# Expert mixing: one-hot rows by two tensor operations, loads on ScalarE's queue, weighing on GpSimd

## The diff under test

The one-hot rows are made by one comparison and one multiplication over four tokens, each of two tensors, in place of four operations with two scalars per partition, and a dot product may stand between the two. The loads of units and gates move from GpSimd's program into ScalarE's. GpSimd weighs the units in place of VectorE; the first is weighed ahead of the last fetches of u rows, and ScalarE rounds it ahead of the gelu of the dots. The multiplication of dots and gates comes after the second split. The first five fetches are spread over five units. The last dots come at two per unit, and the first loads one unit earlier.

```diff
-IDS_AT, TABLE_AT = 15, NK - 6
+IDS_AT, TABLE_AT = 15, NK - 7
...
-    return 20 + BATCHES + (3 * (n - AHEAD - SPREAD) + 1) // 2
+    return min(NSLOT, 20 + BATCHES + 2 * (n - AHEAD - SPREAD))
...
@@ act_program
+            if n == TABLE_AT:
+                act.wait_ge(outer, BATCHES + GR)
+                for s in range(2):
+                    act.wait_ge(saved[s], 16 * (NBLK // 2 + 1))
+                for q in range(2):
+                    load_gates(q)
+                for g in range(SLOTS):
+                    load_units(g)
         spill(NK - 1)
+        round_w(0)
         act.wait_ge(rows_used, NSLOT)
         mine.at(act, "gelu")
         A_(own.dots, own.dots, ACT.Gelu).then_inc(mine.sem, 1)
-        round_w(0)
         for g in range(NK - 1):
             if g + 2 < NK:
                 hi(act, NK + g + 2)
             round_w(g + 1)
+            if g < NK - SLOTS:
+                act.wait_ge(ready, g + 1)
+                load_units(g + SLOTS)
+                if g % GQ == GQ - 1 and g // GQ + 2 < NK // GQ:
+                    load_gates(g // GQ + 2)
...
@@ pool_program
+        def weigh(g):
+            q = g // GQ
+            pool.wait_ge(g_in[q % 2], 16 * (q // 2 + 1))
+            pool.wait_ge(gel_in[g % SLOTS], 16 * (g // SLOTS + 1))
+            y = unit_in[:, g % SLOTS].rearrange("p (b t) -> p b t", t=GB)
+            nc.gpsimd.tensor_tensor(y, y, mb.g[:, q % 2, :, g % GQ], ALU.mult).then_inc(weighed, 1)
...
-                for s in range(len(own.rows)):
-                    fetch(s)
+            if IDS_AT <= n < IDS_AT + len(own.rows):
+                fetch(n - IDS_AT)
...
+        weigh(0)
         for s in dots_of(NK - 1):
             fetch(s + len(own.rows))
         for g in range(NK):
             for s in mixes_of(g - 1):
                 if s + len(own.rows) < NSLOT:
                     fetch(NSLOT + s + len(own.rows))
-            if g < NK - SLOTS:
-                pool.wait_ge(ready, g + 1)
-                load_units(g + SLOTS)
-                if g % GQ == GQ - 1 and g // GQ + 2 < NK // GQ:
-                    load_gates(g // GQ + 2)
+            if g + 1 < NK:
+                weigh(g + 1)
...
@@ dve_program
-        def hots(m):
-
-            r = m % GR
+        def match(m):
+
             dve.wait_ge(outer, m + 1)
-            for t in range(GT):
-                col = slice(m * GT + t, m * GT + t + 1)
-                oh = V.tensor_scalar(tb.rows[:, r, t], c["iota"], e.rowT[:, col], e.gateT[:, col], ALU.is_equal, ALU.mult)
-            oh.then_inc(hot, 1)
+            V.tensor_tensor(tb.rows[:, m % GR], c["iota"].unsqueeze(1).broadcast_to([P, GT, P]),
+                            e.rowT[:, m * GT:(m + 1) * GT].unsqueeze(2).broadcast_to([P, GT, P]),
+                            ALU.is_equal).then_inc(hot, 1)
+
+        def scale(m):
+            dve.wait_ge(hot, 2 * m + 1)
+            V.tensor_tensor(tb.rows[:, m % GR], tb.rows[:, m % GR],
+                            e.gateT[:, m * GT:(m + 1) * GT].unsqueeze(2).broadcast_to([P, GT, P]),
+                            ALU.mult).then_inc(hot, 1)
...
-        weigh(0)
-        mine.at(dve, "gate")
-        V.tensor_tensor(own.dots, own.dots, own.gate, ALU.mult).then_inc(mine.sem, 1)
         rest(0)
         for g in range(NK - 1):
-            weigh(g + 1)
             if g + 2 < NK:
                 lo(dve, V, NK + g + 2)
             rest(g + 1)
+            if g == 0:
+                mine.at(dve, "gate")
+                V.tensor_tensor(own.dots, own.dots, own.gate, ALU.mult).then_inc(mine.sem, 1)
             for s in mixes_of(g):
                 add(s)
```

More of the change, by code:

```diff
@@ L519, in outers @@
             per, r = LOOP * BATCHES // SPREAD, m % GR
-            pe.wait_ge(hot, it * per + (m + 1))
+            pe.wait_ge(hot, it * (2 * per) + (2 * m + 2))
             if r % 2 == 0:
@@ L626, in round_w, with load_gates, load_units @@
             A_(mb.wh[:, g % 2], unit_in[:, g % SLOTS], ACT.Copy).then_inc(rounded, 1)
+        def load_gates(q):
+            src = e.gtab.rearrange("b j n -> j b n")[:, :, q * GQ * GB:(q + 1) * GQ * GB]
+            act.dma_start(mb.g[:, q % 2].rearrange("p b i t -> p b (i t)"), src).then_inc(g_in[q % 2], 16)
+        def load_units(g):
+            act.wait_ge(spilled[g % SLOTS], 16 * (g // SLOTS + 2))
+            act.dma_start(unit_in[:, g % SLOTS], e.htab[g]).then_inc(gel_in[g % SLOTS], 16)
         hi(act, 1)
@@ L862, in add, with rest @@
             ins.then_inc(rows_used, 1)
+        def rest(g):
+            dve.wait_ge(rounded, g + 1)
+            V.tensor_tensor(mb.wl[:, g % 2], unit_in[:, g % SLOTS], mb.wh[:, g % 2].bitcast(F32),
+                            ALU.subtract).then_inc(ready, 1)
         for turn in range(nb - 1):
@@ L872, in dve_program @@
                 dve.wait_ge(turned, 2 * OWN)
+            dots = list(dots_of(n))
             for m in batches_of(n + 1):
-                hots(m)
-            for s in dots_of(n):
-                dot(s)
[L878 to L888, removed]
-        weigh(0)
-        mine.at(dve, "gate")
-        V.tensor_tensor(own.dots, own.dots, own.gate, ALU.mult).then_inc(mine.sem, 1)
+                match(m)
+                if dots:
+                    dot(dots.pop(0))
+                scale(m)
+            for s in dots:
+                dot(s)
         rest(0)
         for g in range(NK - 1):
-            weigh(g + 1)
             if g + 2 < NK:
```

## The program it belongs to

```python
ids = jnp.take_along_axis(cand_id, pos, axis=-1).reshape(tb, PEER_HEADS * PEER_TOPK)
gate = jax.nn.softmax(top_s, axis=-1).reshape(tb, PEER_HEADS * PEER_TOPK)
u = u_emb[ids]
act = jax.nn.gelu(jnp.einsum('ted,td->te', u, xb).astype(jnp.float32), approximate=False)
w = (gate * act).astype(xb.dtype)
return jnp.einsum('te,ted->td', w, v_emb[ids])
```

## The kernel as it stood

| what | value |
|---|---|
| time, median of 3 | 3235.57 us (3234.73 to 3235.62) |
| time of the profiled execution | 3233.74 us |
| its span | 3231.7 us |
| granted TensorE clock, mean | 0.983 |
| TensorE matmul busy | 3118.4 us (96%) |
| VectorE busy | 1994.8 us (62%) |
| ScalarE busy | 1245.5 us (39%) |
| GpSimd busy | 808.9 us (25%) |
| DMA | 516.99 MB, mean 160 GB/s |

### Its profile

The page is one execution under the profiler, slowest core; times in us unless marked ns, Lnnn a source line. Parts: engine busy times, 40 slices in busy tenths (PEclk is TensorE's granted clock), DMA queues, the critical chain, the costliest instruction groups (busy, mean ns, idle before and its releaser), DMA issues. The chain is left out here.

```text
span 3231.7 us, 49840 instructions
## 1 busy us (share of the span) xinstructions
PE 3118.4 (96%) x19273; PEld 2870.4 (89%) x19273; DVE 1994.8 (62%) x3528; ACT 1245.5 (39%) x1892; POOL 808.9 (25%) x644
## 2 busy tenths in 40 slices
PE   8999899999999989999999999999999899899999
PEld 8966689999999989999999999998887799678887
DVE  7344489989999768777775323354454466553333
ACT  4234323457777533333334212232233333333132
POOL 0010206777666534444420101101000000201011
PEclk9999899999999999999999999999999899999999
DMA  4210224589999989999972322223222000223231
GB/s 157 80 33 1 85 78 160 187 288 335 332 331 331 352 310 338 343 334 333 346 264 80 110 74 96 73 84 103 85 78 70 4 1 1 85 72 114 82 102 67
DMA packets 149138, 516.99 MB, mean 160 GB/s; under 512 B 18160, under 2 KB 34672, under 8 KB 145648
## 3 DMA queue, kind: packets, MB, share of 16 engines
q1 hardware_dynamic: 75632, 279.93, 25.4%
q0 software_dynamic: 51456, 184.57, 16.4%
q10 hardware_dynamic: 21888, 50.34, 4.0%
HBM read 462.35 MB, written 52.43 MB: 159 GB/s over the span
## 5 line engine op out<-in xcount | busy, mean ns | idle before, releaser
L185 DVE TENSOR_TENSOR w_lo<-ring,w_hi 128x1024 fp32r<-128x1024 f32 (+2 forms) x157 | 205.9, 1311 | 551.2 <-ACT w_hi L179 551.2
L179 ACT ACTIVATE w_hi<-ring 128x1024 fp32r<-128x1024 f32 (+2 forms) x170 | 190.0, 1118 | 436.8 <-PE ps L245 363.0
L245 PE MATMUL ps<-f_hn_hi,w_hi 128*128 128x264 f32 (+1 forms) x1056 | 281.0, 321 | 9.1 <-DVE f_hn_lo L939 8.3
L245 PE MATMUL ps<-f_hn_lo,w_hi 128*128 128x264 f32 (+1 forms) x1056 | 279.6, 320 | 0.0
L245 PE MATMUL ps<-f_hn_hi,w_lo 128*128 128x264 f32 (+1 forms) x1056 | 279.5, 319 | 0.0
L485 ACT ACTIVATE w_hi<-ring 128x1024 fp32r<-128x1024 f32 x170 | 179.9, 1058 | 206.2 <-PE ps L544 205.2
L544 PE MATMUL ps<-units_hi,w_hi 128*128 128x384 f32 x680 | 230.7, 339 | 24.9 <-DVE units_lo L887 24.9
L513 PE MATMUL ps<-hn_hi,w_hi 128*128 128x384 f32 x680 | 232.4, 342 | 4.7 <-POOL w_lo L489 4.7
L489 DVE TENSOR_TENSOR w_lo<-ring,w_hi 128x1024 fp32r<-128x1024 f32 x144 | 176.8, 1227 | 92.0 <-ACT w_hi L485 92.0
L544 PE MATMUL ps<-units_hi,w_lo 128*128 128x384 f32 x680 | 229.6, 338 | 0.0
L544 PE MATMUL ps<-units_lo,w_hi 128*128 128x384 f32 x680 | 229.4, 337 | 0.0
(11 more groups left out here) (476 smaller groups left out, 8296.2 us busy)
## 6 DMA issues: line engine op xcount, KB each, us to landing
ring<-in_w_uv SPq DMA_DIRECT2D x256, 512.0 KB, 6.0
ring<-in_f_up SPq DMA_DIRECT2D x88, 512.0 KB, 3.4
expert_units<-scratch ACTq DMA_DIRECT2D x128, 192.0 KB, 4.3
gate_table<-peer ACTq DMA_DIRECT2D x24, 1024.0 KB, 8.6
peer<-gate_table POOLq DMA_DIRECT2D x16, 1536.0 KB, 13.4
peer<-expert_units POOLq DMA_DIRECT2D x128, 192.0 KB, 5.9
ring<-in_w_in SPq DMA_DIRECT2D x29, 512.0 KB, 3.5
ring<-in_w_late SPq DMA_DIRECT2D x25, 512.0 KB, 3.4
```

What stands on the lines that cost most here:

```text
L179: self.nc.scalar.activation(self.h[:, self.slot(k), 0:self.cols], e.ring[:, self.ring(k), 0:self.cols], ACT.Copy).then_inc(e.hi_done, 1)
L185: self.nc.vector.tensor_tensor(self.l[:, self.slot(k), 0:self.cols], e.ring[:, self.ring(k), 0:self.cols], self.h[:, self.slot(k), 0:self. ...
L245: mm = nc.tensor.matmul(e.ps[:, bank + hf, 0:tokens.width], lhsT[:, wt.slot(k), col], rhs(part, c)[:, cut], start=(c == 0 and j == 0), sto ...
```

## Timing with the edit

The kernel now needs 4.5% more time.

The changed kernel takes 3386.86 us (median of 6 runs, 3384.75 to 3394.31), beside 3238.54 us for the kernel before (median of 6 runs, 3234.73 to 3254.39): a ratio of 1.0453, with a 95% interval of 1.0428 to 1.0477. The medians lie 148 us apart.

A forecast was written before the change was run, and what follows sets the result against it. The prediction took TensorE to bound the phase at 4.15 us a unit, with a slower ring of waits added in the mix stage. Its terms, 60 - 14 - 10 - 5 = +31 us, gave 3265 us, range 3235 to 3295 us.

The forecast's parts named there:

- The ring of waits: Mix stage: add, fetch, weighing, rounding and split wait in a circle, slower than TensorE's 4.15 us a unit; cost 60 us.
- The size of one turn: Mix stage: one pass from split to split takes 4.46 us, about 4.6 us with hand-overs, 0.45 us above TensorE's 4.15 us.
- a turn with a second add: Mix stage: seven units carry a second add, costing 1.2 us each, 8 us in all.
- waits for late unit loads: TensorE's other 14.1 us of waits, ending with a late unit load, disappear in the slower pace of the mix stage.
- The gap ahead of the mix: Between hidden and mix stage: some 10 of TensorE's 13.7 us wait go, as unit 0 no longer stands behind the last dots.
- a DMA backlog: Between hidden and mix stage: queued DMA keeps what remains of TensorE's 13.7 us wait after some 10 us go.
- The fetch burst: TensorE's early 4.7 us wait for GpSimd goes, as the first five row fetches no longer delay its splits at once.
- The one-hot rows: Making them in the new form costs nothing either way, since TensorE has hardly any wait on them.

## Review

### Why the prediction was right in its direction and wrong in its size

The forecast was 3265 us, with 3235 to 3295 us as the range; the kernel took 3386.9 us.

- **The ring of waits: right.** The forecast said that GpSimd's fetch waits for VectorE's add, the weighing stands behind the fetch, rounding and split behind the weighing, and the next add behind the split, and that this ring would set the mix stage's pace in place of TensorE. This is the main cause of the measured outcome: the mix stage took 678.3 us in place of 548.8 us before the change, and with nothing changed but the order of the two statements on GpSimd, weighing first and then the fetch, it took 567.1 us and the kernel 3274.5 in place of 3386.9 us. The splits stood 4.16 us apart again.
- **The size of one turn: the step that failed.** The forecast took the fetch at 0.96 us, from a place in the trace where VectorE was idle at its start, and the turn at 4.6 us. The turn measured 5.38 us, and the fetch 1.72 us in most turns. The weighing had left VectorE, so VectorE went from the add straight to the split of the next weights, a 1.22 us operation, and the fetch started inside it. With that split held back until after the weighing, the fetch took 0.98 us in the same order on GpSimd. The term of the ring was forecast at 60 us; 116 turns of 5.38 instead of 4.15 us are 143 us, and a turn with a second add is longer still (6.85 us, 1503.00 to 1509.85). The trace of the kernel before could have warned: in the hidden stage, with VectorE at work, the median fetch took 1.68 us. The Trainium skill, in "SBUF — State Buffer", section "SBUF: two separate sides", says that VectorE operations with two SBUF inputs and GpSimd operations that read SBUF share one pair of ports, that the first to start holds it for its whole instruction, and that the other is blocked. The fetch that starts inside a split agrees with it: it ended 0.86 us after the split's end. A split that began 0.18 us after a fetch did not: with the weighing ahead of the fetch it took its usual 1.23 us, and the fetch 0.97 us. So when within a fetch the exclusion holds stays open.
- **The mix stage as a whole.** The forecast put the ring's 60 us against 14 us of waits for late unit loads that would vanish, +46 us. It came to +129.5 us, which is near 143 less 14. TensorE's waits for units are now almost all the ring's (110 waits, 113.7 us).
- **The gap ahead of the mix: right, but paid for elsewhere.** Of TensorE's wait of 13.7 us between hidden and mix stage 10 us were to go, and the stretch from the last gelu to the first split shrank by 11.5 us; several moves were to shorten it, and which of them did is not shown. The forecast left the rest to a DMA backlog in that place. The backlog came earlier and on another engine: the first six loads, two of gates and four of units, held ScalarE 18.0 us inside the hidden stage, and TensorE stood still 12.5 us for weights that ScalarE had not rounded.
- **The fetch burst: small.** The first five row fetches, now spread over five units, were to end a wait of 4.7 us of TensorE for GpSimd's splits; two waits of 1.7 and 0.9 us are left.
- **The one-hot rows: wrong.** They were said to cost nothing either way, since TensorE hardly waited for them before (2.4 us). After, it waited 22 times, 12.3 us ahead of matmuls and, in part at the same time, 18.8 us ahead of weight loads. With the one-hot rows and the order of the dots put back, the kernel took 3368.5 us, 18 us less, and the hidden stage 17 us less.

The sum by the traces, +152.9 us of span: +129.5 us in the mix stage, +27.1 us in the hidden stage, of which 17 us are the one-hot rows and most of the rest the held ScalarE, -11.5 us in the gap, +8.9 us in later code that the change doesn't touch, and -1.1 us ahead of the hidden stage. Even with the ring opened the kernel stayed slower than before, 3274.5 against 3238.3 us: the hidden stage kept its cost, and the mix stage was still 18 us longer.

With the weighing back on VectorE and everything else as changed the kernel took 3298.1 us, more than with the weighing left on GpSimd but ahead of the fetch (3274.5 us). So it was not GpSimd's slower weighing, 1.04 us against 0.55 us on VectorE, that cost most of the time, but its place behind a wait.

### What to carry to other kernels

When work moves to an engine whose program waits, follow the wait back to see whether it closes a ring with the work that was moved; add up one turn, and compare it with the pace of the engine that should set the time. Put what the critical engine needs next ahead of prefetches that wait for buffers, not behind them. Take the duration of each step from a place where its neighbours are as they will be after the change: the freed engine's next operation moves up, and may stand beside the step.

### What the runs showed of the hardware

- An indirect fetch issued by GpSimd took 0.94 to 0.98 us with VectorE idle at its start, and 1.72 us where it started during a 1.22 us split of VectorE. In the changed kernel one that started at 1505.03, within the second of two adds in a row (1503.47, 2.67 us for both), took 1.97 us and ended 0.86 us after that add, as the one inside a split ended 0.86 us after the split.
- With the weighing back on VectorE, TensorE stood still for 2.84 us until 1514.12; from 1515.0 to 1518.4 its granted clock was 0.50 (1.2 GHz) and its matmuls started 0.32 us apart, and then it was 1.00 again. Its waits in that mix stage so cost more than their own length.
- A load issued from ScalarE's queue usually takes 0.33 us of issue, but behind a load of gates it held ScalarE far longer: 7.74 us for the load of one unit in the kernel that weighs on VectorE again. From the timeline of the changed kernel, the first six loads, in two merged rows:

```profile
1117.81 11.21 ACTq L630 DMA_DIRECT2D peer<-gate_table  x2
1129.06 6.66 ACTq L634 DMA_DIRECT2D peer<-expert_units  x4
1135.82 1.06 ACT L485 ACTIVATE w_hi<-ring 128x1024 fp32r<-128x1024 f32 x1 [17.97 <-issue]
```

ScalarE issued nothing else for 18 us. On GpSimd's queue, before, one load of gates took 1.49 us and one of a unit 0.59 us of GpSimd's time. The program's packets rose from 149,138 to 202,386 for the same 516.99 MB: the moved loads are 67,840 packets on ScalarE's queue (89,728 less 21,888), and were 14,592 on GpSimd's (51,456 less 36,864). That the number of packets is what holds ScalarE is not shown.
